# Crossing the gate-up and down products of a mixture of experts over 16 experts instead of 4

### What does this kernel compute?

```python
def moe_ffn(h, w_router, b_router, w_gate_up, b_gate_up, w_down, b_down):
    ...
    def expert_block(args):
        xb, e = args
        gu = xb @ w_gate_up[e] + b_gate_up[e]          # w_gate_up[e]: 1024 x 2048
        x_glu, x_lin = jnp.split(gu, 2, axis=-1)
        x_glu = jnp.minimum(x_glu, SWIGLU_LIMIT)
        x_lin = jnp.clip(x_lin, -SWIGLU_LIMIT, SWIGLU_LIMIT)
        act = (x_glu * jax.nn.sigmoid(SWIGLU_ALPHA * x_glu)) * (x_lin + 1.0)
        return act @ w_down[e] + b_down[e]             # w_down[e]: 1024 x 1024
    ...

def reference(...):
    ...
        x = x + mixed @ w_out
        h2 = rmsnorm(x, g_ffn).reshape(Bsz * S, D)
        x = x + moe_ffn(h2, w_router, b_router, w_gate_up, b_gate_up, w_down, b_down).reshape(Bsz, S, D)
    return rmsnorm(x, g_final)
```

### Which lines change?

From expert 16 on, TensorE, ScalarE and VectorE use the crossed order that only the last body had: gate-up product n+1, then down product n. The uncrossed order stays for experts 0 to 15 and for the extra tasks. The order of the loads and what each waits for stay as they are. In the crossed order `combine` (adding a finished expert's rows to the tokens) and `turn_back` stand in the middle of the gate-up product of the odd tasks. Apart from that, the first 2 MB load behind the full ring becomes two of 1 MB, each behind one row block.

```diff
+PLAIN = BODIES // 2
...
+            def load_first(e):
+
+                s = gu_slot(e, 0)
+                for n, signal in enumerate((first_loaded, slot_loaded[s])):
+                    sp.wait_ge(gu_freed, n + 1)
+                    source = w_gate_up[e].rearrange("(i p j) n -> i p j n", p=P, j=GU_ROWS)
+                    sp.dma_start(ring[:, s + n, :], source[0, :, n, :]).then_inc(signal, 16)
...
-            with sp.Fori(0, BODIES - 1) as it:
+            for j in range(TPB):
+                follow(0, j, first=(j == 0))
+            with sp.Fori(1, BODIES - 1) as it:
                 for j in range(TPB):
                     follow(it, j)
...
+                    if k == 0 and j == 2:
+                        pe.wait_ge(first_loaded, 16)
...
+            def crossed(it, j, first=False):
+
+                n, pair, q, b = it * TPB + j, it * (TPB // 2) + j // 2, j // 2, j % 2
 
                 def midway():
-                    pe.wait_ge(ys_ready, first + 3)
-                    combine(0, 1)
-                    pe.wait_ge(actT_ready, first + 3)
-                    turn_back(pair + 2)
...
+                    pe.wait_ge(ys_ready, n)
+                    combine(1 - q, 1)
+                    pe.wait_ge(actT_ready, n)
+                    turn_back(pair + 1)
+
+                pe.wait_ge(gu_read, n + 1)
+                gate_up(it, j, b, q, pair, midway if b else None)
+                if b:
+                    wait_for_back(pair + 1)
+                else:
+                    wait_for_back(pair)
+                    pe.wait_ge(actT_ready, n)
+                gather(pair + 1, b)
+                if not first:
+                    pe.wait_ge(actT_ready, n)
+                    pe.wait_ge(ys_ready, n)
+                    if not b:
+                        combine(1 - q, 0)
+                    if j:
+                        down(it, j - 1)
+                    else:
+                        down(it - 1, TPB - 1)
+                pe.wait_ge(xsT_ready, pair * 2 + (b + 3))
+                turn_act(n, ps[6])
...
-            with pe.Fori(BODIES // 2, BODIES - 1) as it:
-                body(it)
-            last_body()
+            crossed(PLAIN, 0, first=True)
+            with pe.Fori(PLAIN, BODIES - 1) as it:
+                for j in range(1, TPB):
+                    crossed(it, j)
+                crossed(it + 1, 0)
+            for j in range(1, TPB):
+                crossed(BODIES - 1, j)
+            last_down()
```

More of the change, by code:

```diff
@@ L325, in build @@
         last_loaded = sem("last_loaded")
+        first_loaded = sem("first_loaded")
         logits_ready = sem("logits_ready")
@@ L457, in wait_for_down, with follow @@
                     sp.wait_ge(down_ready, it * TPB + (j + 1))
-            def follow(it, j):
+            def load_first(e):
[4 more added lines that the diff above has]
+                    sp.dma_start(ring[:, s + n, :], source[0, :, n, :]).then_inc(signal, 16)
+            def follow(it, j, first=False):
                 for i in range(4):
+                    if first and i == 0:
+                        load_first(TPB * it + j + 2)
+                        continue
                     wait_for_gate_up(it, j, i)
@@ L805, in task, with crossed, crossed_first, crossed_next @@
                     sum_gates(pair + 1, 1 - parity)
-            def last_body():
-                n = E - TPB
-                pair = n // 2
-                sigmoid(n)
[L812 to L828, removed]
+            def crossed(it, j):
+                n, pair, b = it * TPB + j, it * (TPB // 2) + j // 2, j % 2
+                q = j // 2
+                if b == 1:
+                    sum_gates(pair + 1, 1 - q)
+                sigmoid(n)
+                copy_gathered(pair + 1, 1 - q, b)
+                return n
+            def crossed_first():
+                copy_act(crossed(PLAIN, 0), ps[6])
+            def crossed_next(it, j):
+                n = crossed(it, j)
+                round_ys(n - 1, q_of(j - 1), (j - 1) % 2)
+                copy_act(n, ps[6])
+            def q_of(j):
+                return j % TPB // 2
             def body(it):
@@ L837, in _ @@
             sum_gates(0, 0)
-            with act.Fori(0, BODIES - 1) as it:
+            with act.Fori(0, PLAIN) as it:
                 body(it)
-            last_body()
+            crossed_first()
+            with act.Fori(PLAIN, BODIES - 1) as it:
+                for j in range(1, TPB):
+                    crossed_next(it, j)
+                crossed_next(it + 1, 0)
+            for j in range(1, TPB):
+                crossed_next(BODIES - 1, j)
+            round_ys(E - 1, 1, 1)
             act.wait_ge(plan_ready, 1)
@@ L1114, in body, with crossed, crossed_next @@
                             copy_back(it * (TPB // 2) + q + 1, 1 - q)
-            def last_body():
-                n = E - TPB
-                next_pair(n // 2, 0)
-                swiglu(n)
[L1121 to L1132, removed]
+            def crossed(it, j):
+                n, pair, q = it * TPB + j, it * (TPB // 2) + j // 2, j // 2
+                if j % 2 == 0:
+                    next_pair(pair, q)
+                else:
+                    copy_back(pair + 1, 1 - q)
+                swiglu(n)
+                return n
+            def crossed_next(it, j):
+                n = crossed(it, j)
+                rest_of_ys(n - 1, (j - 1) % TPB // 2, (j - 1) % 2)
+            with dve.Fori(0, PLAIN) as it:
                 body(it)
@@ L1170, in _ @@
             dve.engine_nop().then_inc(table_ready, 1)
-            with dve.Fori(BODIES // 2, BODIES - 1) as it:
-                body(it)
-            last_body()
+            crossed(PLAIN, 0)
+            with dve.Fori(PLAIN, BODIES - 1) as it:
+                for j in range(1, TPB):
+                    crossed_next(it, j)
+                crossed_next(it + 1, 0)
+            for j in range(1, TPB):
+                crossed_next(BODIES - 1, j)
+            rest_of_ys(E - 1, 1, 1)
             dve.wait_ge(plan_ready, 1)
@@ L1466, in body @@
                         turn_back(pair + 1)
[L1468 to L1500, removed]
-                def midway():
-                    pe.wait_ge(ys_ready, first + 3)
-                    combine(0, 1)
-                    pe.wait_ge(actT_ready, first + 3)
-                    turn_back(pair + 2)
[L1508 to L1515, removed]
@@ new lines, in crossed @@
+            def crossed(it, j, first=False):
+                n, pair, q, b = it * TPB + j, it * (TPB // 2) + j // 2, j // 2, j % 2
+                def midway():
+                    pe.wait_ge(ys_ready, n)
[17 more added lines that the diff above has]
+                        down(it, j - 1)
+                    else:
+                        down(it - 1, TPB - 1)
+                pe.wait_ge(xsT_ready, pair * 2 + (b + 3))
+                turn_act(n, ps[6])
@@ L1516, in last_body, with last_down @@
+            def last_down():
+                n = E - 1
+                pe.wait_ge(ys_ready, n + 1)
                 combine(1, 0)
-                pe.wait_ge(actT_ready, first + 4)
-                down(it, 3, last=True)
+                pe.wait_ge(actT_ready, n + 1)
+                down(BODIES - 1, TPB - 1, last=True)
             start_sum(3)
@@ L1526, in _ @@
             pe.wait_ge(back_cleared, 1)
-            with pe.Fori(0, BODIES // 2) as it:
+            with pe.Fori(0, PLAIN) as it:
                 body(it)
-            pe.wait_ge(xsT_ready, BODIES // 2 * TPB + 2)
-            pe.wait_ge(ys_ready, BODIES // 2 * TPB + 1)
+            pe.wait_ge(xsT_ready, PLAIN * TPB + 2)
+            pe.wait_ge(ys_ready, PLAIN * TPB + 1)
             for t in range(NT):
```

### What does the profiler show before the change?

How to read it: one execution, slowest core, us unless ns; L and a number is a source line. 1 busy time by engine, 2 the same in 40 slices (tenths; PEclk the granted TensorE clock), 3 DMA queues, 4 the chain that set the end, 5 groups by cost and what they waited for, 6 DMA issues and landing times.

```text
span 1130.3 us, 14001 instructions
## 1 busy us (share of the span) xinstructions
PE 1048.0 (93%) x5704; PEld 525.9 (47%) x5704; DVE 300.1 (27%) x617; ACT 229.6 (20%) x532; POOL 72.6 (6%) x106
## 2 busy tenths in 40 slices
PE   8999999999999989989999879999998998989995
PEld 7988997444343333333333333343333333334442
DVE  5467666412121212121212121112121212111211
ACT  5456544311111111111110001111111111111112
POOL 3043722000000000000000000000000000000000
PEclk9999999999999999999999979999999999999998
DMA  9983545899999999999999999999999999999985
GB/s 318 387 321 113 214 164 213 313 426 428 428 429 428 428 428 430 428 429 429 428 430 429 429 429 427 429 427 428 429 429 429 429 428 427 430 429 427 428 364 206
DMA packets 43636, 436.80 MB, mean 386 GB/s; under 512 B 5328, under 2 KB 5328, under 8 KB 18896
## 3 DMA queue, kind: packets, MB, share of 16 engines
q1 hardware_dynamic: 43152, 435.23, 92.4%
q0 software_dynamic: 448, 1.06, 0.3%
HBM read 435.23 MB, written 1.05 MB: 386 GB/s over the span
## 4 chain that ended last, share of the span: by engine, by line
PE 54%; DMA 38%; DVE 4%; ACT 2%; issue 1%; POOL 0%; SPq 0%; DVEq 0%; ACTq 0%
DMA ring<-in_w_down 38%; PE ps L1426 19%; PE ps L1446 16%; PE ps L1223 9%; PE ps L1380 3%; PE ps L1215 2%; PE ps L1411 1%; DVE w_low L875 1%; PE ps L1389 1%; PE ps L1434 1%; DMA g_mix_b<-in_g_mix 1%; ACT act_T L792 1%; ACT p_sb L753 1%; PE ps L1547 1%; DVE p_sb L983 0%
## 5 line engine op out<-in xcount | busy, mean ns | idle before, releaser
L1426 PE MATMUL ps<-ring,xsT 128*64 128x512 f32 x2048 | 453.3, 595 | 2.5 <-DVEq L1170 2.5
L1446 PE MATMUL ps<-ring,act_T 128*64 128x512 f32 x1024 | 242.3, 625 | 59.6 <-DMA ring<-in_w_down 51.4
L1426 PEld LDWEIGHTS ps<-ring,xsT 128*64 128x64 f32 x2048 | 146.1, 137 | 275.6 <-issue 269.8
L1446 PEld LDWEIGHTS ps<-ring,act_T 128*64 128x64 f32 x1024 | 73.8, 143 | 206.3 <-issue 137.5
L1079 DVE TENSOR_SCALAR glu<-ps 128x512 f32<-128x512 f32 x32 | 22.1, 692 | 369.5 <-PE ps L1426 369.5
L1090 DVE SCALAR_TENSOR_TENSOR ys_low<-ps,slot_gate,ys_high 128x512 fp32r<-128x512 f32 x32 | 24.0, 751 | 352.8 <-ACT ys_high L796 352.8
L788 ACT ACTIVATE sig<-glu 128x512 f32<-128x512 f32 x32 | 20.2, 630 | 440.6 <-DVE glu L1079 440.6
L1223 PE MATMUL ps<-hT,w_high 128*128 128x256 f32 x576 | 108.5, 288 | 0.6 <-DVEq L920 0.4
L875 DVE TENSOR_TENSOR w_low<-ring,w_high 128x512 fp32r<-128x512 f32 x111 | 87.4, 803 | 55.5 <-ACT w_high L661 55.1
L1223 PEld LDWEIGHTS ps<-hT,w_high 128*128 128x128 f32 x576 | 89.3, 191 | 2.0 <-issue 0.9
L661 ACT CAST w_high<-ring 128x512 fp32r<-128x512 f32 x112 | 67.9, 619 | 69.8 <-PE ps L1223 58.9
(11 more groups left out here) (239 smaller groups left out, 630.4 us busy)
## 6 DMA issues: line engine op xcount, KB each, us to landing
ring<-in_w_gate_up SPq DMA_DIRECT2D x128, 2048.0 KB, 26.8
ring<-in_w_down SPq DMA_DIRECT2D x63, 2048.0 KB, 23.8
ring<-in_w_in SPq DMA_DIRECT2D x20, 1024.0 KB, 14.2
ring<-in_w_out SPq DMA_DIRECT2D x4, 1024.0 KB, 4.9
ring<-in_w_conv_o SPq DMA_DIRECT2D x2, 1024.0 KB, 14.0
ring<-in_w_attn_o SPq DMA_DIRECT2D x2, 1024.0 KB, 14.0
ring<-in_w_down SPq DMA_DIRECT2D x2, 1024.0 KB, 7.9
x_res<-in_x SPq DMA_DIRECT2D x2, 512.0 KB, 3.7
```

The costliest lines, as they stand in the source:

```text
L1426: ins = pe.matmul(bank[lo:lo + 64, :], xsT[parity][:, k, stationary], ring[:, s, 512 * g:512 * g + 512], start=(k == 0), stop=(k == KD - 1))
L1446: ins = pe.matmul(ps[7][64 * half:64 * half + 64, :], act_T[:, lo:lo + 64], w[:, 512 * half:512 * half + 512], start=(k == 0), stop=(k == ...
```

### How fast was the old version?

| | before |
|---|---|
| median of 3 runs | 1134.38 us |
| profiled execution, time | 1132.0 us |
| its span | 1130.3 us |
| PE (TensorE) busy | 1048.0 us (93%) |
| DVE busy | 300.1 us (27%) |
| ACT busy | 229.6 us (20%) |
| weights and inputs read | 435.23 MB, 386 GB/s over the span |
| chain that ended last | PE 54%, DMA 38% |
| gate-up matmuls, L1426 | 453.3 us busy, 2048 of 595 ns |
| down matmuls, L1446 | 242.3 us busy, 1024 of 625 ns, 59.6 us idle before them |

### What was predicted before the run?

The prediction took the stream of weights, not TensorE, to bound the kernel from mid-expert 5 to expert 27. A 13 us loss at the crossing, less 6 at the end and 1.5 from the split load, gave 1140 us, between 1136 and 1143.5.

### Faster or slower?

Slower: a run takes 0.8% more time than it did.

The changed kernel takes 1142.67 us, the median of 4 runs (1141.49 to 1145.59), beside 1134.62 us for the kernel before on the same chip: a ratio of 1.008, with a 95% interval of 1.0059 to 1.0101. It is slower by about 0.8%, 8.0 us. The profiled executions have spans of 1139.7 us after and 1130.3 us before, 9.4 us apart, and those 9.4 us can be followed in the traces.

What follows compares the result with a forecast made beforehand.

Steps and rivals of the forecast that it cites:

- From expert 5 to 27 the stream of weights bounds the kernel: Middle of expert 5 to expert 27: weight loads, not TensorE, set the pace, 29.36 us an expert without a hole.
- The crossing at expert 16 loses about 13 us: At expert 16: down 17's load waits behind gate-up product 17, landing at 725 instead of 712.4 us; about 13 us lost.
- the turn at expert 28: Existing crossing at expert 28: 38.4 us from 1014.58 through half of the down product at 1049.47, used to forecast expert 16.
- At the end the hole ahead of the last down weights shrinks: Ahead of down 31: TensorE has caught up and waits for down 30; hole from 8 to about 2 us, 6 back.
- The split first load gives 1.5 us: Hole of 206 to 216 us: load starts one row block, 1.8 us, sooner, the whole stream with it; 1.5 us back.
- The sum, 13 - 1.5 - 6 = 5.5 us, and 1140 us: Whole kernel: crossing loss less both gains makes 5.5 us more, from 1134.4 to 1140 us; chance of slower 0.81.
- The way to the other side that was named: Places free sooner than at expert 28, hole only 6 us, end returns 8: 1131 us; faster by over 0.2%: chance 0.06.

### Why was the prediction right in its direction and short in its size?

**The main cause: one hole in the stream of weights, 13.7 us long, at the place where the order becomes crossed.** The crossed order puts gate-up product 17 ahead of down product 16, so that the place of the down weights comes free for an issue at 717.69 us instead of 701.17, while the stream runs dry at about 706 (156 GB/s between 705 and 707 us); between 704 and 722 us the transfers moved 101 GB/s, against 428 before. That TensorE's lateness behind the stream, 16 to 18 us from the plan, decides it, is shown by three runs. With the crossing moved to expert 24, where TensorE has caught up to 3.8 us, there was no hole and the kernel took 1130.69 us. With it at expert 20 the hole was 2 us and the time 1131.32 us. With it at expert 24 and 13.7 us of useless matmuls ahead of it, the hole came back and the time was 1141.26 us, about that of the changed kernel. Lateness alone does not do it: in the kernel before, with the same plan and no crossing there, the transfers kept 427 to 429 GB/s.

Step by step:

- *From expert 5 to 27 the stream of weights bounds the kernel, at 29.36 us an expert, so that a break in it moves all that follows.* Right: with a break of 13.7 us, down 30 landed 13.6 us later against down 15 than at that pace.
- *The crossing at expert 16 loses about 13 us, by the turn at expert 28 carried over to 16.* Right in its size. The prediction had the place issued at 717 to 718 and landing at 725; it was issued at 717.69, and a load onto idle queues landed 7.6 us later. By those two numbers alone the loss is 12.1 us, from 713.2, where 659.35 + 2 x 29.36 less half a down load (4.9) would have put it, to 725.3. The other 1.5 us were not lost to slow transfers behind the hole: by the bytes the stretch from 704 to 722 us alone is worth 13.7 us, and from 740 to 1100 us the transfers moved 428 GB/s. Part of the difference is that the first load landed early against those behind it: from its landing to that of the fifth load after it went 25.3 us, where the stream's pace gives 24.5. Where the rest lies was not found, nor why with the crossing at 24 the stream came some 2 us later at down 30 than at 29.36 us an expert. That the load went out when it was forecast is in part luck. From the start of gate-up product 16 to the issue went 42.1 us, where the prediction counts 38.4 and about 2 for slower first matmuls, as combining and turning back stand in the middle of gate-up product 17 (9.3 us from its start to its second half, against 7.45 at expert 29 before); but gate-up product 16 also began 0.8 us sooner, and the two misses partly cancel.
- *At the end the hole ahead of the last down weights shrinks from 8 us to 2, and gives back 6 us.* Right in its mechanism: TensorE waited for the last half of down 30. It gave back 5.0 us. The term is 1.0 too large for two reasons of about half a microsecond each. The first half of the last down weights was issued only at about 1113 us, when the first half of down product 30 was done, and landed 7.4 us behind down 30, so that the hole kept about 2.5 us and not 2. Then the last quarter of the product waited 0.45 us for its last 1 MB, which was issued at 1117.5 and took 9.11 us; before, all 32 matmuls ran on without a wait.
- *The split first load gives 1.5 us, since the stream starts 1.8 us sooner and everything behind it follows.* This is the step that failed. The stream did start sooner and was 0.48 MB, 1.1 us, ahead at 232 us. Then it ran into the wait for the place of down 1, which down product 0 frees at 232.7 us, whatever the first load does: from 232 to 241 us it moved 364 GB/s instead of 421, and the lead was gone. The split alone, put into the kernel before, gave a ratio of 1.0006 (0.9996 to 1.0016); taken out of the changed kernel it left 1143.05 us against 1142.67. It is worth nothing that can be measured. Nor is it shown to cost the 0.8 us by which the stream ran late at down 15: six profiled kernels with the split load had the same half of expert 6's down weights between 389.07 and 391.19 us, two without it at 389.17 and 389.38. The prediction had looked at the hole that the split fills and not at the next wait behind it.
- *The sum, 13 - 1.5 - 6 = 5.5 us, and 1140 us.* In the traces it is 13.6 + 0.8 - 5.0 = 9.4 us; the medians are 8.0 us apart. The time, 1142.67 us, is near the upper end of the range given, 1136 to 1143.5, because the gain that failed to come (2.3 us with the 0.8 that the stream ran later), the gain at the end (1.0 us) and the hole (0.6 us) all erred to the same side.

The way to the other side that was named, a hole of only 6 us with the whole 8 us back at the end, did not come about: the place came free 42.1 us after the start of the first crossed gate-up product, later and not sooner than the 38.4 us read from the crossing at expert 28.

The two parts that the change brings are thus worth: a longer crossed stretch, 5.0 us at the end here, and 4.3 us with the crossing at expert 24, where the stream ran 2.6 us later and the kernel is 2.9 us faster than before by the medians (0.28%, interval 0.18% to 0.38%; the profiled spans are 1.7 us apart); and the split load, nothing.

### What carries over to other kernels?

Where a stream of loads bounds a kernel, an engine's order may be changed freely only as long as it frees each place before the stream asks for it. So add up, at the very place of the change, how far the engine is behind there, how long it now takes to the freeing, and how long a load takes on idle queues (7.6 us here for 2 MB), and change the order where the engine has caught up. Another way was not tried: to issue the loads in the order in which their places now come free, so that the gate-up loads of expert 19, whose places gate-up product 17 had freed by 711.84 us, do not stand behind the down load that waited until 717.69. An earlier start of a load is worth only what the next wait in the same queue leaves of it.

### What did the runs show of the hardware that was not expected?

A load of 2 MB that meets idle queues landed 7.59 us after its issue before the change and 7.6 after it, where the stream's pace gives 4.9 us for 2 MB: 2.7 us more. The Trainium skill, page "DMA: Bandwidth & Descriptors", section "Anatomy of one DMA — SWDGE (gpsimd) path", gives a fit of 2.0 us and the bytes over 436 GB/s, an estimate of 6.8 us for 2 MB by that page; it is for the path through GpSimd, and for these loads, issued by SyncE, the measured 7.6 us decides.

The DMA share does not tell the pace: just behind the split load of the changed kernel, the queues were fully busy and moved 10% less. Its stretches and then those of the kernel before:

```profile
217.00:220.00 3.00, 3.00 (x20) 1.13 (x16) 0.00 (x0) 0.00 (x0) 0.00 (x0) 1.00 1.03 388
220.00:223.00 3.00, 3.00 (x18) 1.00 (x16) 0.00 (x0) 0.00 (x0) 0.00 (x0) 1.00 0.99 399
```

```profile
217.00:220.00 3.00, 3.00 (x18) 1.12 (x16) 0.00 (x0) 0.00 (x0) 0.00 (x0) 1.00 1.02 437
```

The split may do this: over these 6 us the six kernels with the split load moved 380 to 417 GB/s, the two with the whole one 426 and 437. By what means it does was not tested.
